# An encoder layer on one core: the first transfers reordered with products of zeros beside them, and one wait of ScalarE placed later

## The chip, the cores and the metric

The kernel runs on one core of a Trainium2 chip. Its engines are TensorE (PE, matrix products and transposes), VectorE (DVE), ScalarE (ACT), GpSimd (POOL) and SyncE (SP); 16 DMA engines move data, fed by queues that SP, ACT and POOL issue to. The metric is the device time of one execution in microseconds (us); lower is better. In the profile q1 is the queue to which SP issues, q10 that of ACT, and q0 that of POOL.

## What is computed

One layer of a bidirectional encoder on 256 tokens of width 2048, in float32: a half-step SwiGLU feed-forward block, a mixer (RWKV-7 in both directions beside differential attention, merged under gates), and a second feed-forward block. Cut to what matters here:

```
def swiglu_ffn(x, w_gu, w_down):
    gate, up = jnp.split(x @ w_gu, 2, axis=-1)
    return (jax.nn.silu(gate) * up) @ w_down

h = x
f = swiglu_ffn(rms_norm(h, ffn1_pre_g), ffn1_w_gu, ffn1_w_down)
h = h + 0.5 * rms_norm(f, ffn1_post_g)
u = rms_norm(h, mix_pre_g)
proj = u @ w_in            # RWKV part, attention part, gate_a, gate_b
...
merged = sigmoid(gate_a) * (y_a @ w_branch_a) + sigmoid(gate_b) * (y_b @ w_branch_b)
```

## The kernel before, in words

Every large product runs over a stream of weight slots. A slot is two blocks of 128 rows by 512 columns of a weight (512 KB). SP loads the slots in order into a ring of four (`raw`, RING = 4, line 494) and loads slot n once `lo_ready` says that slot n-4 has been split. ScalarE rounds a slot to `whi` (L532), VectorE forms the remainder `wlo` (L1026), and TensorE then does twelve products of 512 columns for the slot (L1660 to L1662: three terms, two blocks, two tiles of tokens). The other operand is the activation, turned by TensorE (`transpose_u`, L1724, a product with the identity `ident`), scaled and rounded by ScalarE to `uhi` (`blocks_hi`, L559), with the remainder `ulo` by VectorE (`blocks_lo`, L1065). Slot j needs blocks 2j and 2j+1 of the activation. The order on each engine is written out by hand.

At the start ScalarE issues, in this order: the first 512 columns of x (`x_in[0]`, L650), the identity (`id_in`, L651), the gain of the first norm (`g1_in`, L653, behind a clearing of its rows by VectorE, L1197, `vr_zero`), the other three quarters of x (L655), and the other constants (L656). TensorE waits for identity and gain, turns the gain (L1791), then turns blocks 0 to 3 of x (L1724), and starts slot 0. Between slots it turns further blocks (4 to 7 behind slot 0, two behind each of slots 1 to 4). GpSimd issues fourteen small vectors and four lambda rows (L2188, L2190) as soon as the rows are cleared; TensorE turns the vectors behind slot 8 (L1786), VectorE uses the lambda rows behind slot 12.

About half way, the gates that the mixer's last projection gives are written by ScalarE to a staging tile `gst_g` (L702) and stored by GpSimd to DRAM (`gate_dram`, L2289; `st_out` counts these stores). Behind the last of them the recurrence over 16 units m begins: products `w_products(0)` (L2046), which ScalarE moves out with a minus sign to `wt` (`minus_w`, L920), then `gh_products` (L2061, L2062). The tile `oc`, which `outputs(0)` writes (L933), shares memory with the staging tile; before the change ScalarE waits for all stores of gates ahead of `minus_w(0)` (L906, L907). VectorE has a wait of its own for them at L1544 and L1545, behind `masked_gh(0)`.

Of the kernel before, what the change touches and what calls it, by code (L numbers as in the profile page):

```python
# [36 lines left out]
F32 = mybir.dt.float32  # L37
# [76 lines left out]
def layer(nc, a, out):  # L114
# [101 lines left out]
    with ctx:  # L216
# [98 lines left out]
        id_in, c_in, g1_in, vr_in, par_in = (sem(n) for n in ("id_in", "c_in", "g1_in", "vr_in", "par_in"))  # L315
# [171 lines left out]
        @block.sync  # L487
        def _(sp):
            for p in passes:
                def load(n, i, u, j, p=p):  # L490
                    s = slot_of(p, u, j)
                    if not (isinstance(n, int) and n < RING):
                        sp.wait_ge(lo_ready, n - RING + 1)
                    sp.dma_start(raw[:, s, :, 0:p.width], p.source(i, u, j)).then_inc(landed[s], 16)
                walk(sp, p, load)
            for t in range(NT):
                for c in range(D // CW):
                    cols = slice(c * CW, (c + 1) * CW)
                    sp.wait_ge(h_t[t], 2 * (D // CW) + c + 1)
                    sp.dma_start(out[0, t * P:(t + 1) * P, cols], F2[0][:, t, cols]).then_inc(out_done, 16)  # L500
            sp.wait_ge(out_done, 16 * H_PARTS)
# [15 lines left out]
        def _(act):  # L517
# [132 lines left out]
            act.dma_start(F1[0][:, :, 0:CW], x_cols[:, :, 0:CW]).then_inc(x_in[0], 16)  # L650
            act.dma_start(kc[:, K_ID:K_SEL], consts[:, K_ID:K_SEL]).then_inc(id_in, 16)  # L651
            act.wait_ge(vr_zero, 1)
            act.dma_start(vrows[R_F1:R_F1 + 16, 0, 0:P], rows(ffn[0][0][0])).then_inc(g1_in, 16)  # L653
# [5 lines left out]
            act.wait_ge(vec_copied, 1)  # L659
            ahead(passes[0], [0])  # L660
            blocks_hi(0, R_F1, 0, 4)
# [15 lines left out]
            def x_landed():  # L677
                for c in range(D // CW):
                    act.wait_ge(x_in[c], 16)
# [226 lines left out]
            for b in range(2):  # L906
                act.wait_ge(st_out[b], 16 * 7)  # L907
# [16 lines left out]
            def outputs(m):  # L924

                b, d = m // 2, m % 2
                act.wait_ge(o_mm, m + 1)
                if d and b >= 2:
                    act.wait_ge(gn_cent, b - 1)
                chunks = ps[0:C, 7, :].rearrange("p (c v) -> p c v", c=NC_)  # L930
                dst = (ob[:, b % 2, :] if d else oc[:, b, :]).rearrange("p (k v) -> p k v", v=P)
                for e in range(2):
                    last = nc.scalar.activation(dst[C * e:C * (e + 1), :, :],  # L933
                                                chunks[:, ::-1, :][:, e::2, :] if d else chunks[:, e::2, :], ACT.Copy)
                last.then_inc(o_ready, 1)
# [76 lines left out]
        def _(dve):  # L1012
# [184 lines left out]
            V.memset(vrows[:, 0, 0:256], 0.0).then_inc(vr_zero, 1)  # L1197
            V.memset(sm[:, GNE], GN_EPS)
            V.memset(sm[:, QS], 0.0).then_inc(ht_lo, 2)
            dve.wait_ge(vec_copied, 1)  # L1200
            ahead(passes[0], [0])
            blocks_lo(0, R_F1, 0, 4)
# [4 lines left out]
            def derived_vectors():  # L1207

                dve.wait_ge(vec_copied, 2)
                dve.wait_ge(id_in, 16)  # L1210
# [440 lines left out]
        def _(pe):  # L1651
# [56 lines left out]
            def transpose_u(e, src, nth, k0, k1):  # L1708

                for k in range(k0, k1):  # L1710
                    if nth == 0 and k % (CW // P) == 0:
                        pe.wait_ge(x_in[k // (CW // P)], 16)
# [76 lines left out]
            pe.wait_ge(id_in, 16)  # L1789
            pe.wait_ge(g1_in, 16)  # L1790
            nc.tensor.transpose(ps[:, 7, 0:16], vrows[R_F1:R_F1 + 16, 0, 0:P], ident[0:16, 0:16]).then_inc(vec_t, 1)  # L1791
            transpose_u(0, F1[0], 0, 0, 4)
# [375 lines left out]
        def _(pool):  # L2168
# [16 lines left out]
            pool.wait_ge(vr_zero, 1)  # L2185
            for v, r, n in VECTORS:
                dst = vrows[r % P:r % P + n, 0, (r // P) * P:(r // P) * P + v.shape[-1]]
                pool.dma_start(dst, v).then_inc(vr_in, 16)  # L2188
# [247 lines left out]
```

## Time and profile before

| | |
|---|---|
| time, median of 3 runs | 2343.06 us (2340.78 to 2344.98) |
| time of the profiled execution | 2347.53 us |
| its span | 2345.7 us, so 1.8 us lie around it |
| TensorE busy | 2304.0 us, 98% of the span |
| VectorE, ScalarE, GpSimd busy | 1503.1, 1118.9, 132.2 us |
| moved by DMA | 451.50 MB, 192 GB/s over the span |

An engine's busy time is the time in which at least one of its instructions ran. The profiled execution lies 4.5 us above the median of the runs, so differences are worked out inside it and then taken from the median.

### The profile page before, as it was taken

To read this page: it belongs to the slowest core of one execution; us is meant where nothing else is said; L and a number is where in the kernel's file an instruction comes from. 1 tells how busy PE (TensorE), PEld (TensorE's weight loads), DVE (VectorE), ACT (ScalarE), POOL (GpSimd) and SP (SyncE) were. 2 spreads that over 40 slices of the span, in tenths; PEclk is the share of its full clock that TensorE was granted. 3 is DMA by queue.
4 is the path that set the end of the run, shared out by engine and by line. 5 is a ranking of instruction groups with operands and counts; after the bars stand their busy time and mean duration, and the time that the engine had idled before them with its cause. 6 is when DMAs were issued, how large, how long until landed. Compare 5 with 4: busy or idle time off the path is not lost.

```text
span 2345.7 us, 32544 instructions
## 1 busy us (share of the span) xinstructions
PE 2304.0 (98%) x12195; PEld 1884.8 (80%) x12195; DVE 1503.1 (64%) x2021; ACT 1118.9 (48%) x1504; POOL 132.2 (6%) x209
## 2 busy tenths in 40 slices
PE   8999999999999999999999999999999999999998
PEld 6888888888888777778787877887888888888886
DVE  4666754566756665997974556656666664476665
ACT  5454443444444665554666444445444443444443
POOL 1000000000000101332002210000000000000000
PEclk9999999999999999999999999999999999999999
DMA  7666666666655856668768313675766666666664
GB/s 241 202 192 195 190 195 194 192 195 191 192 195 171 244 168 194 191 200 295 211 211 215 118 56 132 224 242 153 225 194 192 195 193 193 193 193 194 192 195 144
DMA packets 229697, 451.50 MB, mean 192 GB/s; under 512 B 23420, under 2 KB 25744, under 8 KB 228176
## 3 DMA queue, kind: packets, MB, share of 16 engines
q1 hardware_dynamic: 207872, 399.82, 55.9%
q0 software_dynamic: 11600, 45.31, 5.8%
q10 hardware_dynamic: 10112, 4.83, 0.8%
q8 instruction: 75, 1.23, 0.2%
q14 instruction: 38, 0.31, 0.0%
HBM read 427.35 MB, written 22.54 MB: 192 GB/s over the span
## 4 chain that ended last, share of the span: by engine, by line
PE 91%; DVE 4%; DMA 2%; ACT 2%; issue 1%; POOL 0%; ACTq 0%; DVEq 0%; SPq 0%
PE ps L1660 28%; PE ps L1662 27%; PE ps L1661 27%; DMA raw<-in_w_in 2%; DVE wlo L1026 1%; PE ps L2076 1%; PE ps L2020 1%; PE ps L2061 1%; PE ps L2062 1%; PE ps L2021 1%; DVE h L1115 0%; ACT whi L532 0%; PE ps L1885 0%; PE ps L2046 0%; DVE gh L1536 0%
## 5 line engine op out<-in xcount | busy, mean ns | idle before, releaser
L1026 DVE TENSOR_TENSOR wlo<-raw,whi 128x1024 fp32r<-128x1024 f32 (+1 forms) x760 | 930.1, 1229 | 694.2 <-ACT whi L532 689.2
L532 ACT ACTIVATE whi<-raw 128x1024 fp32r<-128x1024 f32 (+1 forms) x760 | 800.8, 1058 | 939.9 <-PE ps L1662 886.3
L1660 PE MATMUL ps<-whi,uhi 128*128 128x512 f32 (+1 forms) x2272 | 897.2, 395 | 8.2 <-DVE ulo L1065 4.1
L1661 PE MATMUL ps<-wlo,uhi 128*128 128x512 f32 (+1 forms) x2272 | 885.3, 390 | 0.0
L1662 PE MATMUL ps<-whi,ulo 128*128 128x512 f32 (+1 forms) x2272 | 885.0, 390 | 0.0
L1660 PEld LDWEIGHTS ps<-whi,uhi 128*128 128x128 f32 x2272 | 427.3, 188 | 106.3 <-issue 11.9
L1662 PEld LDWEIGHTS ps<-whi,ulo 128*128 128x128 f32 x2272 | 427.4, 188 | 89.7
L1661 PEld LDWEIGHTS ps<-wlo,uhi 128*128 128x128 f32 x2272 | 427.8, 188 | 84.1
L1660 PE MATMUL ps<-whi,hthi 128*128 128x512 f32 x704 | 273.9, 389 | 0.0
L1661 PE MATMUL ps<-wlo,hthi 128*128 128x512 f32 x704 | 273.9, 389 | 0.0
L1662 PE MATMUL ps<-whi,htlo 128*128 128x512 f32 x704 | 273.9, 389 | 0.0
L1170 DVE STREAM_TRANSPOSE hr<-hm 32x256 f32<-32x256 f32 x352 | 153.3, 436 | 5.7
L1661 PEld LDWEIGHTS ps<-wlo,hthi 128*128 128x128 f32 x704 | 132.1, 188 | 27.5
L1660 PEld LDWEIGHTS ps<-whi,hthi 128*128 128x128 f32 x704 | 132.1, 188 | 27.5
L1662 PEld LDWEIGHTS ps<-whi,htlo 128*128 128x128 f32 x704 | 132.1, 188 | 27.3
L2195 POOL DMA_DIRECT2D h_dram<-h x1 | 0.7, 748 | 711.6 <-DVE h L1115 711.6
L1536 DVE TENSOR_TENSOR gh<-ps,kc 128x512 f32<-128x512 f32 x32 | 20.6, 686 | 23.8 <-PE ps L2062 23.8
L2076 PEld LDWEIGHTS ps<-sv,gh 128*64 128x64 f32 x448 | 20.3, 136 | 13.4 <-ACT sv L958 6.2
L2061 PE MATMUL ps<-mb,wt 64*128 64x128 f32 x256 | 30.1, 290 | 0.8 <-ACT wt L920 0.8
L1159 DVE SCALAR_TENSOR_TENSOR hm<-ps,sm,sg 128x512 f32<-128x512 f32 x44 | 30.9, 743 | 0.0
L2076 PE MATMUL ps<-sv,gh 128*64 128x64 f32 x448 | 29.1, 234 | 1.3 <-DVE gh L1536 1.3
L559 ACT ACTIVATE uhi<-ps,vec 128x256 fp32r<-128x256 f32 x40 | 16.3, 471 | 26.0 <-PE ps L1724 25.8
(306 smaller groups left out, 1405.9 us busy)
## 6 DMA issues: line engine op xcount, KB each, us to landing
raw<-in_ffn_w_gu SPq DMA_DIRECT2D x352, 512.0 KB, 4.4
raw<-in_ffn_w_down SPq DMA_DIRECT2D x176, 512.0 KB, 4.4
raw<-in_w_in SPq DMA_DIRECT2D x160, 512.0 KB, 4.0
raw<-in_w_out SPq DMA_DIRECT2D x32, 512.0 KB, 4.0
raw<-in_w_branch_a SPq DMA_DIRECT2D x16, 512.0 KB, 4.4
raw<-in_w_branch_b SPq DMA_DIRECT2D x16, 512.0 KB, 5.0
gate_dram<-gst_g POOLq DMA_DIRECT2D x8, 512.0 KB, 5.7
gbuf<-gate_dram POOLq DMA_DIRECT2D x8, 512.0 KB, 5.1
```

The lines of the kernel that those rows point to most:

```text
L532: nc.scalar.activation(whi[:, s, :, 0:p.width], raw[:, s, :, 0:p.width], ACT.Copy).then_inc(hi_ready, 1)
L1026: V.tensor_tensor(wlo[:, s, :, 0:p.width], raw[:, s, :, 0:p.width], whi[:, s, :, 0:p.width].bitcast(F32), ALU.subtract).then_inc(lo_ready, 1)
L1159: last = V.scalar_tensor_tensor(out=hm[:, t, :], in0=ps[:, 2 * gu.pair(1) + t, :], scalar=rstd(e, t), in1=sg[:, t, :], op0=ALU.mult, op1=A ...
L1170: last = V.transpose(dst[:, a], src[:, r])
L1660: mm(o, at, w_, start=(j == 0 and k == 0), stop=False)
L1661: mm(o, at, l_, start=False, stop=False)
L1662: return mm(o, bt, w_, start=False, stop=(j == p.slots - 1 and k == SB - 1))
L2020: mm(o[:, 0:2 * C], beta[r, m, c * C:(c + 1) * C], q[r, at:dd + 1:dd - at, scan_columns(m)], start=True, stop=True)
L2021: last = mm(o[:, 2 * C:4 * C], q[r, at + 2, :], q[r, 0:at + 2:at + 1, :], start=True, stop=True)
L2061: mm(o, wt[r, m % 2, c, :], mb[r, m % 2, c, 0:2 * C], start=True, stop=False)
L2062: last = mm(o, ik[r, c, :], q[r, at:dd + 1:dd - at, scan_columns(m)], start=False, stop=True)
L2076: return mm(ps[rows_, 7, c * P + h * C:c * P + (h + 1) * C], gh[:, m % 2, NC_ * h + c, cols], sv[:, m % 2, c, h * C:(h + 1) * C], start=Tr ...
```

## The change

Three things are changed. First, the opening transfers: the identity goes to SP's queue ahead of the weights, the first quarter of x is cut in two halves of 256 columns (`x_head`, and the rest, still `x_in[0]`), the gain goes between them, and one semaphore `idg_in` counts identity and gain. GpSimd's small vectors and lambda rows now wait until `x_in[0]` has landed. ScalarE and VectorE treat blocks 0 and 1 of the activation ahead of weight slot 0, not behind it. Second, TensorE gets products whose operands and results nobody uses: 8 of 512 columns before it waits for identity and gain, and 4 more behind blocks 0 and 1. Their operand is a part of `F1[2]` (`hthi1`) that VectorE clears first (128x512, a second count of `vr_zero`). Third, ScalarE's wait for the stores of gates moves from ahead of `minus_w(0)` to `outputs(0)`.

```
+            sp.dma_start(kc[:, K_ID:K_SEL], consts[:, K_ID:K_SEL]).then_inc(idg_in, 16)
             for p in passes:
...
-            act.dma_start(F1[0][:, :, 0:CW], x_cols[:, :, 0:CW]).then_inc(x_in[0], 16)
-            act.dma_start(kc[:, K_ID:K_SEL], consts[:, K_ID:K_SEL]).then_inc(id_in, 16)
+            act.dma_start(F1[0][:, :, 0:SB * P], x_cols[:, :, 0:SB * P]).then_inc(x_head, 16)
             act.wait_ge(vr_zero, 1)
-            act.dma_start(vrows[R_F1:R_F1 + 16, 0, 0:P], rows(ffn[0][0][0])).then_inc(g1_in, 16)
+            act.dma_start(vrows[R_F1:R_F1 + 16, 0, 0:P], rows(ffn[0][0][0])).then_inc(idg_in, 16)
+            act.dma_start(F1[0][:, :, SB * P:CW], x_cols[:, :, SB * P:CW]).then_inc(x_in[0], 16)
...
+            blocks_hi(0, R_F1, 0, SB)
             ahead(passes[0], [0])
-            blocks_hi(0, R_F1, 0, 4)
+            blocks_hi(0, R_F1, SB, 4)
...
             for g in range(ZG):
                 act.wait_ge(zs_in[g], ZS_LANDED)
-            for b in range(2):
-                act.wait_ge(st_out[b], 16 * 7)
...
                 act.wait_ge(o_mm, m + 1)
+                if m == 0:
+                    for parity in range(2):
+                        act.wait_ge(st_out[parity], 16 * 7)
...
             V.memset(vrows[:, 0, 0:256], 0.0).then_inc(vr_zero, 1)
+            V.memset(F1[2][:, 0:2, :].bitcast(F32), 0.0).then_inc(vr_zero, 1)
...
+            blocks_lo(0, R_F1, 0, SB)
             ahead(passes[0], [0])
-            blocks_lo(0, R_F1, 0, 4)
+            blocks_lo(0, R_F1, SB, 4)
...
+            def zero_products(n):
+                zeros = F1[2][:, 0:2, :].rearrange("p k t -> p (k t)")
+                for _ in range(n):
+                    mm(ps[:, 3, :], zeros[:, 0:P], zeros, start=True, stop=True)
+
+            pe.wait_ge(vr_zero, 2)
+            zero_products(8)
+            pe.wait_ge(idg_in, 16 * 2)
             nc.tensor.transpose(ps[:, 7, 0:16], vrows[R_F1:R_F1 + 16, 0, 0:P], ident[0:16, 0:16]).then_inc(vec_t, 1)
-            transpose_u(0, F1[0], 0, 0, 4)
+            transpose_u(0, F1[0], 0, 0, SB)
+            zero_products(4)
+            transpose_u(0, F1[0], 0, SB, 4)
...
             pool.wait_ge(vr_zero, 1)
+            pool.wait_ge(x_in[0], 16)
             for v, r, n in VECTORS:
```

In the order of instructions, TensorE at the start of the program, before: the gain, eight transposes (blocks 0 to 3, two each), and the first three products of slot 0.

```order
L1791 MATMUL ps<-kc,f1 128x16
L1724 MATMUL ps<-kc,h1 128x128 x8
L1660 MATMUL ps<-whi,uhi 128x512
L1661 MATMUL ps<-wlo,uhi 128x512
L1662 MATMUL ps<-whi,ulo 128x512
```

The same place after: eight products of zeros stand first and four more in the middle of the transposes; nothing else has moved.

```order
L1801 MATMUL ps<-hthi1 128x512 x8
L1806 MATMUL ps<-kc,f1 128x16
L1733 MATMUL ps<-kc,h1 128x128 x4
L1801 MATMUL ps<-hthi1 128x512 x4
L1733 MATMUL ps<-kc,h1 128x128 x4
L1667 MATMUL ps<-whi,uhi 128x512
L1668 MATMUL ps<-wlo,uhi 128x512
L1669 MATMUL ps<-whi,ulo 128x512
```

ScalarE at the start of the recurrence, before, with the semaphores that each row waits for: `wt` is `minus_w`, `oc` is `outputs(0)`, `sv` moves values and states out.

```order
L702 ACTIVATE gst_g<-ps,sm 128x512
L920 ACTIVATE wt<-ps 128x4x2x64 [waits st_out0,xin_zs_in3,st_out1,xin_zs_in2,w_mm,xin_zs_in1,xin_zs_in0]
L914 ACTIVATE sv<-ps 64x2x128 [waits vt_mm]
L914 ACTIVATE sv<-ps 64x2x128
L920 ACTIVATE wt<-ps 128x4x2x64 [waits w_mm]
L958 ACTIVATE sv<-ps 64x128 [waits s_mm]
L914 ACTIVATE sv<-ps 64x2x128 [waits vt_mm]
L914 ACTIVATE sv<-ps 64x2x128
L958 ACTIVATE sv<-ps 64x128 [waits s_mm] x2
L933 ACTIVATE oc<-ps 64x256 [waits o_mm]
```

After: the two `st_out` have moved from the first row of `wt` to the first row of `oc`, nine instructions further.

```order
L706 ACTIVATE gst_g<-ps,sm 128x512
L922 ACTIVATE wt<-ps 128x4x2x64 [waits xin_zs_in3,xin_zs_in2,w_mm,xin_zs_in1,xin_zs_in0]
L916 ACTIVATE sv<-ps 64x2x128 [waits vt_mm]
L916 ACTIVATE sv<-ps 64x2x128
L922 ACTIVATE wt<-ps 128x4x2x64 [waits w_mm]
L963 ACTIVATE sv<-ps 64x128 [waits s_mm]
L916 ACTIVATE sv<-ps 64x2x128 [waits vt_mm]
L916 ACTIVATE sv<-ps 64x2x128
L963 ACTIVATE sv<-ps 64x128 [waits s_mm] x2
L938 ACTIVATE oc<-ps 64x256 [waits st_out1,st_out0,o_mm]
```

## Rows read from the trace of the kernel before

**Rows 1.** The page: TensorE's busy us, share of the span, instructions.
```profile
PE 2304.0 (98%) x12195; PEld 1884.8 (80%) x12195; DVE 1503.1 (64%) x2021; ACT 1118.9 (48%) x1504; POOL 132.2 (6%) x209
```

**Rows 2.** TensorE's waits: who for whom, total us, times, longest.
```profile
PE ps L1791 <- DMA f<-in_ffn_pre_g: 9.3, 1, 9.3
```

**Rows 3.** Timeline of the first 13 us: start, length, engine, instruction.
```profile
0.75 0.51 ACTq L650 DMA_DIRECT2D h<-in_x  x1
...
0.86 0.27 DVE L1197 MEMSET f<- 128x256 f32 x1 [0.86 <-PEq L2426]
...
1.81 0.44 ACTq L653 DMA_DIRECT2D f<-in_ffn_pre_g  x1
...
5.61 1.28 ACT L658 ACT_TABLE_LOAD   x1 [5.61 <-issue]
...
9.25 0.26 PE L1791 MATMUL ps<-kc,f 16*128 16x16 f32 x1 [9.25 <-DMA f<-in_ffn_pre_g]
...
9.44 1.97 PE L1724 MATMUL ps<-kc,h 128*128 128x128 f32 x8
...
9.76 1.06 ACT L532 ACTIVATE whi<-raw 128x1024 fp32r<-128x1024 f32 x1
...
10.72 1.55 ACT L559 ACTIVATE uhi<-ps,vec 128x256 fp32r<-128x256 f32 x4
...
10.93 1.23 DVE L1026 TENSOR_TENSOR wlo<-raw,whi 128x1024 fp32r<-128x1024 f32 x1 [9.77 <-ACT whi L532]
...
12.99 0.79 PE L1660 MATMUL ps<-whi,uhi 128*128 128x512 f32 x1 [1.59 <-DVE ulo L1065]
```

**Rows 4.** Timeline of the first product, transposes and second product.
```profile
18.28 1.18 PE L1724 MATMUL ps<-kc,h 128*128 128x128 f32 x8
...
19.21 0.48 PE L1660 MATMUL ps<-whi,uhi 128*128 128x512 f32 x1
...
22.04 0.60 PE L1724 MATMUL ps<-kc,h 128*128 128x128 f32 x4
```

**Rows 5.** DMA issues of 0-1, 1-2, 2.2-2.4, 12.1-12.9 us: KB, us to landing.
```profile
raw<-in_ffn_w_gu SPq DMA_DIRECT2D x1, 512.0 KB, 5.8
...
h<-in_x ACTq DMA_DIRECT2D x1, 512.0 KB, 6.5
...
kc<-in_consts ACTq DMA_DIRECT2D x1, 64.0 KB, 7.4
...
f<-in_ffn_pre_g ACTq DMA_DIRECT2D x1, 8.0 KB, 7.3
...
h<-in_x ACTq DMA_DIRECT2D x1, 512.0 KB, 9.5
...
raw<-in_ffn_w_gu SPq DMA_DIRECT2D x1, 512.0 KB, 9.0
```

**Rows 6.** Traffic in 3-4, 4-5, 6-7, 14-15 us: packets, MB, engine share.
```profile
q10 hardware_dynamic: 62, 0.13, 33.7%
...
q10 hardware_dynamic: 83, 0.17, 50.0%
...
q10 hardware_dynamic: 100, 0.07, 24.4%
...
q0 software_dynamic: 29, 0.04, 89.7%
```

**Rows 7.** Timeline of TensorE and ScalarE from 1305 us on.
```profile
1305.72 1.26 ACT L702 ACTIVATE gst_g<-ps,sm 128x512 f32<-128x512 f32 x2 [4.77 <-PE ps L1662]
...
1308.85 1.09 PE L2046 MATMUL ps<-mb,zs 64*64 64x128 f32 x16
...
1310.95 0.60 ACT L920 ACTIVATE wt<-ps 128x512 f32<-128x512 f32 x1 [3.96 <-DMA gate_dram<-gst_g]
...
1311.60 0.50 PE L2061 MATMUL ps<-mb,wt 64*128 64x128 f32 x4 [0.79 <-ACT wt L920]
```

**Rows 8.** Timeline of GpSimd, 34 to 60 us.
```profile
40.01 0.71 POOL L2179 TENSOR_TENSOR sm<-sm 128x2 f32<-128x2 f32 x1 [28.99 <-DVE sm L1038]
```

More of the change, by code:

```diff
@@ L314, in layer @@
         act_link, dve_link, pool_link = sem("act_link"), sem("dve_link"), sem("pool_link")
-        id_in, c_in, g1_in, vr_in, par_in = (sem(n) for n in ("id_in", "c_in", "g1_in", "vr_in", "par_in"))
+        idg_in, c_in, vr_in, par_in = (sem(n) for n in ("idg_in", "c_in", "vr_in", "par_in"))
+        x_head = sem("x_head")
         x_in = [sem(f"x_in{c}") for c in range(D // CW)]
@@ L677, in x_landed @@
             def x_landed():
+                act.wait_ge(x_head, 16)
                 for c in range(D // CW):
@@ L1209, in derived_vectors @@
                 dve.wait_ge(vec_copied, 2)
-                dve.wait_ge(id_in, 16)
+                dve.wait_ge(idg_in, 16 * 2)
                 dve.wait_ge(c_in, 16)
@@ L1710, in transpose_u @@
                 for k in range(k0, k1):
-                    if nth == 0 and k % (CW // P) == 0:
+                    if nth == 0 and k == 0:
+                        pe.wait_ge(x_head, 16)
+                    if nth == 0 and (k == SB or k % (CW // P) == 0 and k):
                         pe.wait_ge(x_in[k // (CW // P)], 16)
@@ L1787, in turn_vectors @@
                 nc.tensor.transpose(ps[:, 4, P:2 * P], vrows[:, 0, P:2 * P], ident).then_inc(vec_t, 1)
-            pe.wait_ge(id_in, 16)
-            pe.wait_ge(g1_in, 16)
+            def zero_products(n):
[5 more added lines that the diff above has]
+            pe.wait_ge(idg_in, 16 * 2)
             nc.tensor.transpose(ps[:, 7, 0:16], vrows[R_F1:R_F1 + 16, 0, 0:P], ident[0:16, 0:16]).then_inc(vec_t, 1)
-            transpose_u(0, F1[0], 0, 0, 4)
+            transpose_u(0, F1[0], 0, 0, SB)
+            zero_products(4)
+            transpose_u(0, F1[0], 0, SB, 4)
             feed_forward(0, F1, ffn1, 0, blocks_beside(0, F1[0], 0) + [
```

## The prediction

> **What bounds the kernel now.** I read the page first: TensorE is busy for 2304.0 of 2345.7 us [rows 1], so it is idle for 41.7 us in all. The second view is TensorE's own waits: the longest by far is the 9.3 us for the gain at the start [rows 2]. So time is won where TensorE waits or runs slowly, and what is won early stays won as long as its weights are there in time. The third view is the timeline of the start. Nothing useful happens on TensorE before 9.25 us, and slot 0 starts at 12.99 [rows 3]. Its twelve products last until 18.28, that is 5.29 us; the twelve of slot 1 run from 19.21 to 22.04, 2.83 us [rows 4]. The eight transposes in front of slot 0 take 1.97 us, the eight behind it 0.93 (18.28 to 19.21) [rows 3, 4]. So TensorE works at about half its pace up to some 18 us. The page prints a full granted clock for these slices; the pace of 0.44 us for a product of 512 columns fits 1.2 GHz, the 0.24 us later 2.4 GHz. Ahead of the rise TensorE had done transposes, stood idle, and streamed from 12.99 on. The fourth view is the timeline at the start of the recurrence: ScalarE could have moved `wt` out at 1309.94, when `w_products(0)` ended, and did so at 1310.95, 4.0 us after its last gate at 1306.98 [rows 7].
>
> **When the first operands land.** Before: the quarter of x is issued at 0.75 and lands after 6.5 us, at 7.25; the identity lands near 8.7 (issued at about 1.3), the gain at 1.81 + 7.3 = 9.11 [rows 3, 5]. The queue is slow to begin: it moves 62 packets of 2 KB in the fourth microsecond and 83 in the fifth, at 50% of 16 engines, hence 8 us / 83 = 96 ns each; in the seventh, mostly 512-byte pieces of the identity, 24.4% for 100 packets give 39 ns [rows 6]. A packet of 1 KB is not in the trace: its price lies between 39 and 96 ns and I take 55. SP's queue, now with 128 small packets first (0.3 us of 16 engines), and ACT's alternate: 96 + 55 = 151 ns for one of each, so 106 packets of `x_head` in a microsecond on 16 engines, not 83. Before, 62 packets by 4.0 and 83 a microsecond put the 256 of the quarter through at 6.3, 1.0 us ahead of their landing. After, with some 80 moved by 4.0, the 256 smaller ones are through at 5.7, `x_head` lands at 6.7, and the gain, 0.4 to 0.5 us behind as it was behind the identity, at 7.2. That is 2.0 us earlier than TensorE's start at 9.25; packets of 96 ns would make it 1.5, of 39 ns 2.3. The 128 packets of the identity on SP's queue are through well before. The table load of ScalarE ends at 6.89 [rows 3] and just misses being the limit.
>
> The Trainium skill ("DMA: Bandwidth & Descriptors", section "Anatomy of one DMA") gives a transfer about 2.0 us plus bytes over 436 GB/s. By that `x_head` would land near 4 us with both queues moving; the trace disagrees, since 512 KB took 6.5 us here. It is rival C below, worked out from rows.
>
> **From there to slot 0.** In the order after, ScalarE does blocks 0 and 1 first (0.39 us each, 1.55 for four), then slot 0 (1.06), and VectorE its remainder (1.23) [rows 3]. At full pace: gain turned at 7.2, block 0 turned at 7.8, both blocks rounded at 8.65, slot rounded at 9.75, remainder at 11.0, slot 0 starts at 11.05. At half pace the transposes cost 0.4 us more: 11.45. The quarter's rest is through 2.4 us behind `x_head` and lands at about 9.1, the four products of zeros in between lie beside ScalarE and VectorE (0.9 or 1.7 us of a gap from 8.2 to 11), so they cost nothing; without that cover they would cost these times. The weights of slot 0 land at 6.5 [rows 5], 0.3 to 0.5 later behind the identity, ahead of 8.65: hidden. The first 8 products of zeros run from about 1.7 (clearing 128x512 takes twice the 0.27 us of 128x256 [rows 3]) for 8 x 0.44 = 3.5 us, to 5.2, ahead of 7.2: hidden too.
>
> **What the zeros are worth.** If TensorE is at full pace when slot 0 starts, the slot takes 2.83 us and not 5.29: 2.46. The trace has no product of zeros, so the bounds are 0 and 2.46. For it: 3.5 us of streaming, then 1.7 us more not long before slot 0, while before nothing but transposes preceded the stream, and the rise came 5.3 us into it. Against it: about 3 us without products stand behind the first burst, and no row shows that products of zeros raise the clock at all. I take the upper end, because TensorE streams in front of slot 0 where it had only turned blocks and stood idle, and a stream is what preceded the rise in the one row that shows it. The Trainium skill ("TensorE: Matmul & The Clock Gate", Part 4) says that the full rate does not engage for transposes. The trace disagrees on the pace: eight took 0.93 us behind the stream against 1.97 before it; by the page my eight early transposes stay slow and the forecast is 0.4 us worse.
>
> Sum at the start: 12.99 - 11.05 = 1.94, plus 2.46, is **4.4 us**, read where slot 1 starts (14.8, not 19.2). The next operands hold: the second quarter of x lands near 2.3 + 9.5 = 11.8 [rows 5], needed at 13.9.
>
> **What is moved out of the way.** GpSimd's eighteen issues began behind the clearing (1.13) [rows 3] and were over at 40.01 - 28.99 = 11.02 [rows 8], so they take at most 9.9 us. Begun at 9.1 they end by 19.0 and, at the 7.3 us that the gain took [rows 5], have landed by 26.3. The vectors are needed behind slot 8, not before 14.8 + 8 x 2.83 = 37.4. GpSimd itself idles for 28.99 us before its next work, of which this uses 8. Hidden; if the cover were gone, each late microsecond would be one of TensorE.
>
> **The gates.** `wt` done at 1310.57 and not 1311.55. TensorE was idle in front of L2061 (1311.60) for 0.79 us, the rest of the wait lay beside its other products. Gain: **0.8 us**, between 0 (if VectorE's chain ends last) and 1.0. Behind ScalarE's wait were queued `minus_w(0)` and `values(0)`, for which TensorE waits. The wait at its new place costs nothing: the store was in at 1310.9, and `outputs(0)` comes behind `gh_products(0)` (1311.60) and the whole of unit 0 [rows 7]; were it late, `minus_w(2)` would be queued behind it next. VectorE's own wait for the stores stays where it is, behind `gh_products(0)` too.
>
> **Sum:** 4.4 + 0.8 = 5.2 us: the profiled execution from 2347.5 to 2342.3, the median from 2343.06 to **2337.9**.
>
> **The rivals.**
> - *A: as above*, 2337.9. Chance 0.45.
> - *B: the clock does not rise for zeros, or falls again in the gap.* Slot 0 starts at 11.45 and takes 5.29: 1.54 + 0.8 = 2.3, so 2340.7. For it: the rise in the trace needed the long stream. Chance 0.31.
> - *C: the transfers land early.* With half the bytes in front of it the gain could be there by 5; then the table load (6.89) holds ScalarE, block 0 is rounded from 6.95, slot 0 starts at 10.25, and with the fast clock the gain is 2.74 + 2.46 + 0.8 = 6.0: 2337.1. Against it: the slow first microseconds. The Trainium skill's page on DMA, cited above, would have it so. Chance 0.11.
> - *D: the start brings nothing.* The gain lands at 8.8 (packets of 1 KB costlier than those of 2 KB, or a later begin of the queue) and the clock is slow as before: slot 0 at 13.05. The gates alone give 0.8: 2342.3. Chance 0.08.
> - *E: slower, by late weights.* GpSimd's loads now fall in 15 to 25 us, when slots 4 to 6 arrive. In 14-15 us 29 of their packets held the engines for 89.7% of the time [rows 6], and slot 4, issued near 12.2, took 9.0 us [rows 5]. After the change slot 4 is issued at about 11.1 and TensorE needs it at 14.8 + 3 x 2.83 + 2 x 0.47 (four transposes) = 24.2, behind ScalarE's 1.06, VectorE's 1.23 and its two blocks at some 0.4 each, 3.2 in all with the gaps. So it costs from a landing at 21.0 on, and the whole gain is lost at 26.2: it would have to take 15.1 us. By 9.0 us it is in at 20.1. Slower by 5 us needs 20 us to land: 2348. Chance 0.05.
>
> **How the numbers follow.** The likeliest is A: 2337.9. About 0.2% (4.7 us) is what a measurement of this kernel can tell from no change; the three runs alone span 4.2 us, so I allow 1.3 us to either side of a median. A lies 0.5 beyond the bound, so six tenths of it count as faster, eight tenths of C, a tenth of B: 0.27 + 0.09 + 0.03, and 0.03 for gains at the start above my bounds: 0.42. Slower: E and a stray of D, 0.06. The same: 0.52. The range goes from C less 1.3, 2335.8, to D, 2342.3; A alone would be 2336.6 to 2339.4.
>
> **What the profile after would show.** Right: L1801 eight times from 1.7 us, L1806 near 7.2, slot 0 at 11.0 with twelve products in 2.8 us, slot 1 at 14.8, no wait of TensorE for weights up to 40 us; L922 begins within 0.1 us of the end of `w_products(0)`, and no idle time stands in front of `gh_products(0)`. Wrong: slot 0 in 5.3 us (B), L1806 behind 8 us (D) or ahead of 6 (C), a wait of ScalarE for `raw` near 20 to 27 us (E). The prediction as a whole fails if TensorE waits anew somewhere behind slot 1 and gives the 4.4 us back.

## The result: faster by 0.29 to 0.48%, 8.4 us where 5.2 were forecast

| | before | after |
|---|---|---|
| median, same chip | 2344.56 us (2340.78 to 2348.46, 6 runs) | 2336.11 us (2333.49 to 2337.25, 6 runs) |
| profiled execution, its span | 2347.53, 2345.7 us | 2336.86, 2335.1 us |

The ratio after to before is 0.9961, 95% interval 0.9952 to 0.9971. The measured median lies inside the range given, but most of the chance stood on "the same", and the gain is 3.2 us larger than the sum. The profiled execution of the kernel before lies 3.0 us above its median here, that of the kernel after 0.8, so the two spans are 10.6 us apart where the medians are 8.4.

The page after has TensorE idle for 32.1 of 2335.1 us, where it was 41.7 [rows 1]; the products of zeros count as work in the 2303.0:

```profile
PE 2303.0 (99%) x12207; PEld 1883.9 (81%) x12207; DVE 1503.2 (64%) x2022; ACT 1119.6 (48%) x1504; POOL 133.5 (6%) x209
```

In TensorE's waits after, nothing is left of the 9.3 us for the gain [rows 2]:

```profile
PE ps L1667 <- DVE ulo L1070: 2.5, 2, 1.5
...
PE ps L1801 <- DVE hthi L1203: 1.7, 1, 1.7
...
PE ps L1988 <- ACT amt L861: 1.6, 1, 1.6
```

The timeline of the start after, to be held against [rows 3, 4]:

```profile
1.27 0.47 ACTq L654 DMA_DIRECT2D f<-in_ffn_pre_g  x1
...
1.73 3.78 PE L1801 MATMUL ps<-hthi 128*128 128x512 f32 x8 [1.73 <-DVE hthi L1203]
...
4.68 1.28 ACT L660 ACT_TABLE_LOAD   x1 [4.68 <-issue]
5.45 0.28 PE L1806 MATMUL ps<-kc,f 16*128 16x16 f32 x1
5.66 1.11 PE L1733 MATMUL ps<-kc,h 128*128 128x128 f32 x4
...
6.43 1.49 PE L1801 MATMUL ps<-hthi 128*128 128x512 f32 x4
...
8.77 0.66 PE L1733 MATMUL ps<-kc,h 128*128 128x128 f32 x4 [0.85 <-DMA h<-in_x]
...
9.64 0.47 PE L1667 MATMUL ps<-whi,uhi 128*128 128x512 f32 x1 [0.21 <-DVE wlo L1031]
...
12.45 1.03 PE L1733 MATMUL ps<-kc,h 128*128 128x128 f32 x8
...
13.24 0.47 PE L1667 MATMUL ps<-whi,uhi 128*128 128x512 f32 x1
```

Slot 1 starts at 13.24 and not 19.21: 6.0 us, where 4.4 were forecast. The first group of transposes is still slow (1.11 us for four), the second is fast (0.66), and slot 0 runs for 2.81 us: TensorE's pace rose beside the second group of zeros.

The issues after, at 0.7 to 1.3 us (KB, us to landing), against [rows 5]:

```profile
h<-in_x ACTq DMA_DIRECT2D x1, 256.0 KB, 3.7
kc<-in_consts SPq DMA_DIRECT2D x1, 64.0 KB, 3.1
f<-in_ffn_pre_g ACTq DMA_DIRECT2D x1, 8.0 KB, 4.1
```

So the gain is there at 1.27 + 4.1 = 5.4 us, not at the forecast 7.2.

**Where the 10.6 us between the two profiled spans came from.** I follow the same row of both traces. Up to the first product with `wup` (932.4 and 926.2) the lead stays at 6.0 to 6.2 us. At the first turn of `rb` (1176.6 and 1171.1) it is 5.5, at the last (1300.0 and 1290.1) it is 9.9, at `gh_products` (1311.60 and 1300.92) it is 10.7, and there it stays. These are the two lines by source, before and then after:

```profile
L1869 PE MATMUL ps<-lwa,wup x32: 376/428/480, 932.4 to 1066.4; 64*128 64x256 f32 x32
L1978 PE MATMUL ps<-kc,rb x16: 270/272/328, 1176.6 to 1300.0; 128*128 128x128 f32 x16
```

```profile
L1886 PE MATMUL ps<-lwa,wup x32: 376/428/480, 926.2 to 1060.3; 64*128 64x256 f32 x32
L1995 PE MATMUL ps<-kc,rb x16: 270/272/330, 1171.1 to 1290.1; 128*128 128x128 f32 x16
```

So 6.0 us came from the start, 0.5 was given back before 1171, 4.4 came from a place that the change doesn't touch, and 0.8 from the gates. In the middle TensorE, before, stood idle and then ran slowly (timeline; the eight products with `xin` take 2.06 us):

```profile
1256.95 0.66 PE L1978 MATMUL ps<-kc,rb 128*128 128x128 f32 x4 [3.59 <-DVE rb L1431]
1257.54 2.06 PE L1948 MATMUL ps<-xin 64*128 64x256 f32 x8
```

After, the same two rows, with 1.14 us for the eight:

```profile
1250.13 0.66 PE L1995 MATMUL ps<-kc,rb 128*128 128x128 f32 x4 [1.45 <-DVE rb L1438]
1250.72 1.14 PE L1965 MATMUL ps<-xin 64*128 64x256 f32 x8
```

The windows of 1240 to 1262 us (TensorE busy, count, granted clock, DMA share, GB/s), before and after:

```profile
1240.00:1262.00 22.00, 18.34 (x202) 0.90 1.03 243
```

```profile
1240.00:1262.00 22.00, 20.20 (x330) 1.00 1.02 288
```

How the 4.4 us divide: between the first and the last turn of `rb` TensorE was busy for 117.95 of 123.4 us before and for 114.67 of 119.0 after, with 1026 and 1024 instructions on record. So 1.1 us of it is less idle time, and 3.3 us is the same work at a faster pace (mean granted clock 0.97 and 1.00). The one wait of 3.59 us became two, 1.6 us for `amt` and 1.45 for `rb`.

At the gates ScalarE now follows the product at once, and no idle time stands in front of L2078, against [rows 7]:

```profile
1299.03 1.09 PE L2063 MATMUL ps<-mb,zs 64*64 64x128 f32 x16
...
1300.23 0.60 ACT L922 ACTIVATE wt<-ps 128x512 f32<-128x512 f32 x1 [3.07 <-PE ps L2063]
...
1300.92 0.50 PE L2078 MATMUL ps<-mb,wt 64*128 64x128 f32 x4
```

### The profile page after: what moved, and what is told of

Its sections match the earlier page's. It is cut to its first block, busy times and chain, and to the rows that moved or that the text cites. A ratio compares the mean times of both kernels' runs of the same rounds, so it can differ in the third digit from the quotient of the medians.

```text
span 2335.1 us, 32570 instructions
## 1 busy us (share of the span) xinstructions
PE 2303.0 (99%) x12207; PEld 1883.9 (81%) x12207; DVE 1503.2 (64%) x2022; ACT 1119.6 (48%) x1504; POOL 133.5 (6%) x209
## 4 chain that ended last, share of the span: by engine, by line
PE 91%; DVE 4%; DMA 2%; ACT 2%; issue 1%; POOL 0%; ACTq 0%; DVEq 0%; SPq 0%; POOLq 0%
PE ps L1667 28%; PE ps L1669 27%; PE ps L1668 27%; DVE wlo L1031 1%; PE ps L2037 1%; DMA raw<-in_w_in 1%; PE ps L2093 1%; PE ps L2078 1%; PE ps L2038 1%; PE ps L2079 1%; DMA xin<-dif_dram 1%; DVE h L1120 0%; DMA n_dram<-nst 0%; PE ps L2063 0%; DVE gh L1543 0%
## 5 line engine op out<-in xcount | busy, mean ns | idle before, releaser
L2078 PE MATMUL ps<-mb,wt 64*128 64x128 f32 x256 | 30.1, 291 | 0.0
L732 ACT ACTIVATE ybuf<-ps 128x256 f32<-128x256 f32 (+1 forms) x28 | 10.8, 384 | 38.4 <-PE ps L1831 38.4
```

The lines of the kernel that those rows point to most:

```text
L2078: mm(o, wt[r, m % 2, c, :], mb[r, m % 2, c, 0:2 * C], start=True, stop=False)
```

## The experiments

The table has every profiled execution. "zt" is the time that GpSimd waits for the store of `zt` to land, "stall" TensorE's longest single wait at 1225 to 1265 us (for `rb`, but for `amt` in start_only, after and late_heads), "stretch" the time from the first product with `wup` to the last turn of `rb`, "gates" the idle time ahead of `gh_products` that is due to `wt`. The ratio is to the kernel before on the same chip, with its 95% interval. In late_heads the stretch ends at a turn that was itself moved, so it can't be held against the others.

| kernel | ratio | slot 0, slot 1 start | zt | stall | stretch | gates |
|---|---|---|---|---|---|---|
| before | | 12.99, 19.21 | 10.6 | 3.6 | 367.6 | 0.8 |
| before_again | one execution | 12.74, 19.15 | 10.2 | 3.7 | 367.3 | 0.9 |
| idle_at_end | 1.0001 (0.9991 to 1.0010) | 12.74, 18.38 | 10.6 | 4.2 | 367.3 | 0.6 |
| gate_only | 0.9996 (0.9987 to 1.0005) | 12.68, 18.66 | 10.2 | 3.7 | 367.5 | 0 |
| order_only | 0.9983 (0.9974 to 0.9992) | 9.64, 14.85 | 10.7 | 4.0 | 366.7 | 0.8 |
| order_gates | 0.9982 (0.9973 to 0.9991) | 10.13, 15.98 | 10.1 | 3.6 | 367.0 | 0 |
| second_zeros | 0.9984 (0.9975 to 0.9993) | 9.80, 13.94 | 10.1 | 3.2 | 365.5 | 0 |
| first_zeros | 0.9975 (0.9965 to 0.9985) | 9.72, 14.60 | 9.1 | 2.4 | 365.2 | 0 |
| zeros_only | 0.9997 (0.9988 to 1.0006) | 12.97, 17.22 | 9.1 | 1.9 | 361.3 | 2.4 |
| zeros_again | 0.9991 (0.9983 to 1.0000) | 12.86, 17.11 | 9.2 | 2.0 | 364.2 | 2.9 |
| idle_at_start | 0.9999 (0.9991 to 1.0008) | 12.92, 18.57 | 9.3 | 2.2 | 364.1 | 2.0 |
| idle_start_gates | 0.9989 (0.9980 to 0.9998) | 12.90, 18.53 | 9.3 | 2.2 | 366.1 | 0 |
| start_only | 0.9982 (0.9973 to 0.9991) | 9.55, 13.16 | 9.0 | 2.2 | 364.9 | 2.2 |
| after | 0.9961 (0.9952 to 0.9971) | 9.64, 13.24 | 9.0 | 1.6 | 363.9 | 0 |
| after_again | 0.9969 (0.9957 to 0.9981) | 9.67, 13.30 | 9.1 | 1.9 | 364.1 | 0 |
| identity_behind | 0.9974 (0.9965 to 0.9983) | 12.12, 16.71 | 9.0 | 2.2 | 362.0 | 0 |
| early_vectors | 0.9971 (0.9955 to 0.9986) | 9.77, 13.40 | 9.2 | 2.3 | 363.5 | 0 |
| late_heads | 0.9969 (0.9957 to 0.9981) | 10.84, 14.49 | 8.8 | 1.6 | 368.3 | 0 |
| idle_30 | one execution | 14.28, 20.24 | 9.0 | 2.2 | 366.6 | 2.6 |
| idle_60 | one execution | 17.43, 22.86 | 9.1 | 2.0 | 366.5 | 0.6 |

### The parts of the change

start_only is the changed kernel with the gates' wait where it was; gate_only is the kernel before with this wait moved; order_only is start_only without the twelve products of zeros; zeros_only is the kernel before with the clearing, the 8 zeros ahead of the wait for the identity and 4 behind block 1. The edit that start_only takes back:

```
+            for b in range(2):
+                act.wait_ge(st_out[b], 16 * 7)
...
-                if m == 0:
-                    for parity in range(2):
-                        act.wait_ge(st_out[parity], 16 * 7)
```

> The change without its third part: ScalarE waits for the stores of gates ahead of minus_w(0), as before. Theory 1 (the start gives 6.0 us, the gates 0.9, and the rest of the 8.4 us is a stall in the middle that comes and goes with the execution): 6 to 7 us under the kernel before, about 1 above the changed one, and TensorE idle 0.8 us in front of gh_products(0). Theory 2 (the gates' wait is worth much more, since it moves what follows): 4 us under the kernel before or less.

gate_only has the opposite of this edit on the kernel before:

```
-            for b in range(2):
-                act.wait_ge(st_out[b], 16 * 7)
...
+                if m == 0:
+                    for parity in range(2):
+                        act.wait_ge(st_out[parity], 16 * 7)
```

> The kernel before with only ScalarE's wait moved to outputs(0). Theory 1: 0.9 us at gh_products(0), so the time is 0 to 2 us under the kernel before, inside what can be told. Theory 2: 3 us or more under it.

order_only takes out of start_only:

```
-            pe.wait_ge(vr_zero, 2)
-            zero_products(8)
...
-            zero_products(4)
```

> The new order of transfers and of blocks 0 and 1, with no product of zeros and the gates' wait as before. Theory 1: the gain of the norm lands near 5.4 us and slot 0 starts near 9.9, at half pace for its 5.3 us, so slot 1 starts near 15.9: 3.3 us under the kernel before. Theory 2 (the zeros do nothing, the clock rises early because the stream begins early): slot 0 in 2.8 us, 6 us under it.

zeros_only adds to the kernel before:

```
+            V.memset(F1[2][:, 0:2, :].bitcast(F32), 0.0).then_inc(vr_zero, 1)
...
+            pe.wait_ge(vr_zero, 2)
+            zero_products(8)
...
-            transpose_u(0, F1[0], 0, 0, 4)
+            transpose_u(0, F1[0], 0, 0, SB)
+            zero_products(4)
+            transpose_u(0, F1[0], 0, SB, 4)
```

> The kernel before with the twelve products of zeros at their places and the transfers in the old order: the first eight end near 5.5 us and the gain lands at 9.1. Theory 1 (products of zeros raise the clock, and it holds through the gap): slot 0 at 12.9 in 2.8 us, 2.5 us under the kernel before. Rival (the clock falls again in the 4 us without products): slot 0 in 5.3 us or in between, 0 to 1 us under it.

The transfers' order alone brings slot 1 forward from 19.21 to 14.85, and the zeros another 1.6 us to 13.24. That is one execution: order_gates, further down, begins with the same instructions, and its slot 1 starts at 15.98, so by that one the order gives 3.2 us and the zeros 2.7. The start itself moves between executions that begin with the same instructions: slot 0 starts at 9.55 to 9.67 us in start_only, after and after_again, but at 10.84 in late_heads, where its weights landed later. The timeline of order_only shows what the zeros save. Slot 0 starts at the same 9.64 us, but a product takes 0.43 us up to about 12.9 and 0.23 from there on; before, the slow pace reached to some 18 us [rows 4]:

```profile
9.64 0.78 PE L1666 MATMUL ps<-whi,uhi 128*128 128x512 f32 x1
...
11.93 0.63 PE L1668 MATMUL ps<-whi,ulo 128*128 128x512 f32 x1
12.35 0.63 PE L1666 MATMUL ps<-whi,uhi 128*128 128x512 f32 x1
...
13.60 0.39 PE L1667 MATMUL ps<-wlo,uhi 128*128 128x512 f32 x1
```

In zeros_only slot 0 takes 3.46 us, between the 2.8 of Theory 1 and the full 5.3, as the rival allowed, and slot 1 starts 2.0 us earlier than before. The median shows nothing that can be told from no change (0.9997, then 0.9991).

In medians the parts don't add up. start_only gives 4.8 us (2340.12 against 2344.88), gate_only nothing that its runs can tell, both together 8.4. The waits show one reason. In start_only the middle is 2.7 us shorter than before, and the gates' wait takes 1.4 us of that back: TensorE stands 2.2 us and not 0.8 ahead of L2077. The store itself takes longer. GpSimd issues it at the same distance behind the last gate (5.24 us of idle time in both), but before ScalarE goes on 3.7 us after the issue (1307.29 to 1310.95) and in start_only 5.1 us. The issue before, then issue and `wt` in start_only, and TensorE's wait there:

```profile
1307.29 0.71 POOL L2289 DMA_DIRECT2D gate_dram<-gst_g  x1 [5.24 <-ACT gst_g L702]
```

```profile
1298.40 0.71 POOL L2306 DMA_DIRECT2D gate_dram<-gst_g  x1 [5.24 <-ACT gst_g L706]
...
1303.49 0.60 ACT L924 ACTIVATE wt<-ps 128x512 f32<-128x512 f32 x1 [5.39 <-DMA gate_dram<-gst_g]
```

```profile
PE ps L2077 <- ACT wt L924: 2.2, 1, 2.2
```

Over the ten traces in which the wait is still ahead of `minus_w(0)`, TensorE stands 0.6 to 0.9 us where ScalarE goes on 3.4 to 3.8 us after the issue (before, before_again, idle_at_end, order_only, idle_60), and 2.0 to 2.9 us where that takes 4.8 to 5.8 us (start_only, zeros_only, zeros_again, idle_at_start, idle_30). The slower store comes with the shorter stall in all of these but idle_60. Why the store takes longer there is open.

### How much each group of zeros does

first_zeros leaves the group of four out of the changed kernel, second_zeros the group of eight; both keep the moved gates' wait.

```
-            zero_products(4)
```

> The changed kernel with the first eight products of zeros and without the four behind blocks 0 and 1. Theory 1 (the first eight bring the rise, and the gap of 4 us without products from 5.5 to 9.6 does not undo it): slot 0 in 2.8 us, time as the changed kernel within 1 us. Theory 2 (the four complete it or hold it): slot 0 at half pace for some or all of its 5.3 us, 1 to 2.5 us above the changed kernel.

```
-            zero_products(8)
```

> The changed kernel without the first eight products of zeros; the four behind blocks 0 and 1 stay. Theory 1 (it is the first burst that raises the clock ahead of slot 0): slot 0 at half pace for 3 to 5.3 us, slot 1 at 14 to 15.5 us, 1.5 to 2.5 us above the changed kernel. Rival (the four suffice): slot 0 in 2.8 us, time of the changed kernel.

With the order and no zeros slot 1 starts at 14.85 to 15.98, with the eight at 14.60, with the four at 13.94, with both at 13.24. The eight alone raise the pace, but it falls in the gap behind them: in first_zeros the second group of transposes waits 2.45 us and then takes 0.96 us, and slot 0 with its twelve products lasts 4.1 us. Here is that kernel's timeline:

```profile
8.80 0.96 PE L1733 MATMUL ps<-kc,h 128*128 128x128 f32 x4 [2.45 <-DMA h<-in_x]
```

### The same kernels again, and the middle

These are the changed kernel, the kernel before and zeros_only, unchanged.

> The changed kernel once more. Theory 1 (the stall of TensorE in front of the turned heads near 1250 us depends on the execution): 7 to 9 us under the kernel before; TensorE idles between 0 and 4 us there, and where it is over 3.5 us its next products run at half pace. Theory 2 (the change itself took the stall away, since all that follows the start lies at other distances): the stall is again no more than 2 us at one place.

> The kernel before once more, for its trace. Theory 1: the wait in front of the turned heads differs from the 3.6 us of the first trace by a microsecond or more, or is split in two. Theory 2: 3.6 us again and half pace behind it. The start as in the first trace: slot 0 near 13.0, slot 1 near 19 us.

> The kernel before with the twelve products of zeros, once more: its first profile was 2341.7 us, the fastest of its eleven runs, whose median was 2344.3. If the clock holds through the gap of 3.7 us only at times, this profile shows slot 0 in 5.3 us or in between, and the median is again 0 to 1.5 us under the kernel before. If the first was typical: slot 0 in 3.5 us and 3 us or more under it.

The stalls repeat in the second trace of each program: 3.6 and 3.7 us, 1.6 and 1.9, 1.9 and 2.0. The slow pace behind them does not come in every execution, though. In the trace of the kernel before, of seven stretches that cover the span, the granted clock is below 1.00 only in that from 1200 to 1300 us. Its 112 executions beside the experiments have a mean granted clock of 0.997 in 68 cases, with 2346.1 us on average, and of 0.999 in 18, with 2341.7. Both traces of this kernel are of the first kind; the twelve executions of the changed kernel have 0.998 or 0.999. So a part of the 8.4 us may be that the changed kernel runs at the lower clock less often; no run tells how much.

late_heads moves the heads' turns one slot later in the changed kernel:

```
-T_LATE, PV_LATE, HEADS_LATE = 5, 6, 9
+T_LATE, PV_LATE, HEADS_LATE = 5, 6, 10
```

> The changed kernel with the turning of the attention heads one weight slot later on TensorE and ScalarE (HEADS_LATE from 9 to 10). Theory 1 (TensorE stands in front of L1995 for VectorE's norm of the heads, which is behind late weights): the idle time there goes, and the kernel is 1 to 3 us under the changed one. Rival (the late weights themselves hold TensorE one slot later): the idle time moves to L1667 and the time stays.

TensorE's waits of late_heads at 1225 to 1265 us show that the idle time moved to other places, and the time is after_again's (0.9969), so Theory 1 fails:

```profile
PE ps L1988 <- ACT amt L861: 1.6, 1, 1.6
PE ps L1977 <- ACT yts L878: 1.6, 1, 1.6
```

What moves it from kernel to kernel? Two kernels add twelve small transposes of 16 columns that nobody reads to the kernel before, once at TensorE's end (there into `ps[:, 7, 0:16]`), once ahead of slot 0 (in the gap there, so slot 0 isn't later):

```
+            for _ in range(12):
+                nc.tensor.transpose(ps[:, 3, 0:16], ident[0:16, :], ident[0:16, 0:16])
```

> The kernel before with twelve idle transposes of 16 columns at the very end of TensorE's program, where VectorE ends last. All four traces without products of zeros show the store of z1t landing after 10.2 to 10.7 us, weights up to 7.4 us late and a stall of 3.6 to 4.0 us near 1250 us; all six with them show 9.0 us and a stall of 1.4 to 2.4. Theory 1 (the length of TensorE's program, by where things come to lie in memory, sets this): 9.0 us and a short stall here too, time 2 to 4 us under the kernel before. Theory 2 (it is the place of TensorE's instruction fetches within the program, or chance): as the kernel before, 10.2 us or more.

> The kernel before with the same twelve idle transposes ahead of weight slot 0, in TensorE's gap from 11.4 to 13.0 us. Both as long as and as far shifted as with the products of zeros, but with no rise of the clock and no time won at the start. Theory 1 and the theory of fetches both expect 9.0 us and the short stall; if it is the time won at the start, or chance, 10.2 us or more and the time of the kernel before.

At the end they leave the store's wait and the stall as they were, at the start they shorten both as the zeros do. The median does not move with either (1.0001 and 0.9999). TensorE's longest wait at 1225 to 1265 us in idle_at_start, beside which ScalarE's longest for weights is 5.6 us:

```profile
PE ps L1980 <- DVE rb L1431: 2.2, 1, 2.2
```

And in idle_at_end, with 7.6 us for the weights:

```profile
PE ps L1978 <- DVE rb L1431: 4.2, 1, 4.2
```

The chain: `norm_heads` (`rb`) is queued on VectorE behind the remainder of a slot whose weights are late, while GpSimd's store of `zt` and its loads of z share the DMA engines with them. GpSimd's timeline shows the store itself, in the kernel before and then in idle_at_start:

```profile
1220.84 0.54 POOL L2322 DMA_DIRECT2D z1t_dram<-zt  x1
...
1232.69 2.15 POOL L2326 DMA_DIRECT2D z1t<-z1t_dram  x2 [10.60 <-DMA z1t_dram<-zt]
```

```profile
1220.60 0.54 POOL L2324 DMA_DIRECT2D z1t_dram<-zt  x1
...
1231.20 2.15 POOL L2328 DMA_DIRECT2D z1t<-z1t_dram  x2 [9.34 <-DMA z1t_dram<-zt]
```

What else is in the traffic there is one packet of 16 KB of an instruction queue. In the kernel before it falls in 1222 to 1223 us, beside the store; in idle_at_start in 1215 to 1216, 5 us ahead of it. Traffic of those microseconds, before and idle_at_start:

```profile
q0 software_dynamic: 71, 0.35, 84.8%
...
q8 instruction: 1, 0.02, 5.5%
```

```profile
q0 software_dynamic: 4, 0.02, 4.4%
...
q8 instruction: 1, 0.02, 5.5%
```

In the seven traces with no instruction or only four added ahead the packet falls within some 2 us of the issue of the store, on either side; in the other thirteen it falls some 4 us or more ahead of it.

The shorter stall alone is not what makes the middle shorter. Seven traces have a granted clock of 1.00 in 1240 to 1262 us, and their stretch is 361.3 to 364.2 us. In the twelve others that can be compared the clock is 0.77 to 0.97 and the stretch 364.9 to 367.6, also in three whose stall is only 2.0 to 2.2 us (idle_start_gates, idle_30, idle_60: 366.1 to 366.6).

### The two factors crossed

order_gates is the changed kernel without any zeros (order_only's edit on it). idle_start_gates is idle_at_start with gate_only's edit.

> The changed kernel without its twelve products of zeros; the gates' wait is moved. Theory K (the middle depends on how many TensorE instructions stand ahead of it, because a 16 KB packet of the instruction queue then falls beside or ahead of the store of zt): no instruction is added, so the store of zt should again need over 10 us of waiting (10.68 in order_only), TensorE should stand some 4 us ahead of the products at 1250, and the moved wait should take away the 0.8 us of idle time ahead of the gated outputs, all that is left of it while the middle stalls: a median of about 2339.2 us. Theory S (each part has its own price, whatever the rest): 2.6 us for the gates' wait as between start_only and the changed kernel, so 2337.4 us, and a stall of 1.5 to 2.4 us in the middle.

> The kernel before, with twelve small idle transposes in TensorE's program ahead of slot 0 and with the gates' wait moved. Theory K: the store of zt waits about 9.3 us, the stall in the middle is about 2.2 us as in idle_at_start (3.6 to 4.2 us before), and nothing takes its gain back at the gates, where idle_at_start stood 2.0 us for ScalarE: 1.7 us from the middle and 0.8 from the gates, a median of about 2342.5 us against 2345.1. Theory S: idle_at_start and gate_only each gave nothing that the runs can tell, so together they give nothing either: 2344.7 to 2345.3 us.

Both medians miss Theory S's numbers by more than Theory K's: order_gates has 2341.35 us (K 2339.2, S 2337.4) and idle_start_gates 2341.57 (K 2342.5, S 2344.7 to 2345.3). With no instruction added, moving the wait moves the ratio by 0.01 to 0.04% (1 to 0.9996, 0.9983 to 0.9982), which the runs can't tell from nothing. With twelve it is worth about 0.1% of 2345 us or more (0.9999 to 0.9989, 0.9982 to 0.9961 and 0.9969). The profiles agree in the column of the gates. The intervals are as wide as these steps, so it is the waits that carry this reading, not the medians. The stretch of idle_start_gates, 366.1 us, is only 1.4 shorter than gate_only's; the clock of 1240 to 1262 us was granted at 0.87 there, where idle_at_start had 1.00. Its trace is of its slowest execution, 2345.10 us, where the ten others took 2340.0 to 2342.1.

### Packet or mere number

The edit is idle_at_start's, with 60 and with 30 transposes:

```
-            for _ in range(12):
+            for _ in range(60):
```

> The kernel before with sixty small idle transposes ahead of slot 0 (they end some 5 us later than slot 0 could begin, so slot 1 starts at about 24 us; only the middle is compared). Theory K, by phase: the packet of the instruction queue stood within 2 us of the issue of the store of zt with no instruction added, 5 to 6 us ahead of it with twelve; packets are 28 to 33 us apart here, so sixty move them by about one such distance and a packet again falls within some 2 us of the store. Its wait is then over 10 us, TensorE's stall at 1250 is 3.5 us or more, and from the first product with wup to the last transpose of rb of the heads it is about 367 us. Rival R (any added instructions help, or what matters is that TensorE runs something ahead of slot 0): the wait is 9.0 to 9.4 us, the stall about 2.2 us, the stretch 364 to 366 us.

> The kernel before with thirty small idle transposes ahead of slot 0. Theory K, by phase: the packets stand about 15 us away from the store of zt on either side, so its wait is at most 9.4 us, the stall at 1250 is about 2 us and the stretch from the first product with wup to the heads' last transposes 364 to 366 us, unless the packet then falls on the 2 MB store of z ahead of it and delays what follows; then the wait is over 10 us too. Rival R (any added instructions help): 9.0 to 9.4 us and about 2.2 us as well. Rival N (chance, no tie to the program): either value, whatever the packet's place.

Neither brought the packet back to the store: it fell in 1210 to 1211 us in idle_60, 14 us ahead of the store at 1225.22, and in 1211 to 1212 in idle_30, 10 us ahead of that at 1221.26. Both waited 9.0 to 9.1 us for the store and stalled for 2.0 to 2.2. That fits the packet's place and the mere presence of instructions alike. The stretch fits neither: 366.5 and 366.6 us, where at most 366 was expected with such waits and stalls, with a granted clock of 0.96 and 0.92 in 1240 to 1262 us. For the store's wait chance is out: over the 20 profiled executions of the table it is 10.1 us or more wherever none or four products were added ahead, and 9.3 or less wherever eight or more instructions were. Beside the stretch, the step of my expectation that failed is how far sixty instructions move the packet.

### Why the gain landed early

identity_behind sends the identity from ScalarE's queue behind the head of x; early_vectors takes out GpSimd's new wait.

```
-            sp.dma_start(kc[:, K_ID:K_SEL], consts[:, K_ID:K_SEL]).then_inc(idg_in, 16)
...
+            act.dma_start(kc[:, K_ID:K_SEL], consts[:, K_ID:K_SEL]).then_inc(idg_in, 16)
```

```
-            pool.wait_ge(x_in[0], 16)
```

> The changed kernel with the identity's transfer back on ScalarE's queue, issued behind the head of x and ahead of the gain. If the gain landed at 5.39 us and not at the predicted 7.2 only because 320 KB less stood ahead of it in its queue (it now follows 256 KB), 64 KB more ahead of it should cost about 0.3 to 0.6 us: the gain lands by 6.0, slot 0 starts at 10.2 to 10.3 and the median is 2337.0 to 2338.0. If the queue that issues matters (the identity's own queue is what gives the early landing), the gain lands later than 6.5 us and slot 0 starts at 11 or later: about 2338.5 us or more.

> The changed kernel without GpSimd's wait for the first stretch of x: its issues of the small vectors begin as early as before the change. If this wait keeps the small rows out of the way of the first transfers, the gain and the two pieces of x land later (gain after 5.8 us, slot 0 after 10.1 us) and the median rises by 0.5 to 1.5 us over the changed kernel's; if the wait is of no use, the gain lands at 5.4, slot 0 starts at 9.6 to 9.7 and the median is within 1 us of 2337.

The queue matters. With the identity behind, every first transfer is later (issues of 0.7 to 1.9 us in identity_behind):

```profile
h<-in_x ACTq DMA_DIRECT2D x1, 256.0 KB, 5.2
kc<-in_consts ACTq DMA_DIRECT2D x1, 64.0 KB, 5.6
...
f<-in_ffn_pre_g ACTq DMA_DIRECT2D x1, 8.0 KB, 6.1
```

Even the head of x, which has the same 256 KB and nothing ahead of it, lands at 5.95 and not 4.45 us. The traffic of the third microsecond goes with it, in the kernel before, in identity_behind and in the changed kernel:

```profile
q1 hardware_dynamic: 66, 0.14, 72.1%
q10 hardware_dynamic: 6, 0.01, 5.1%
```

```profile
q1 hardware_dynamic: 48, 0.10, 82.7%
q10 hardware_dynamic: 1, 0.00, 0.3%
```

```profile
q10 hardware_dynamic: 159, 0.16, 52.8%
q1 hardware_dynamic: 101, 0.06, 28.2%
```

Where weights in 2 KB packets stand first in SP's queue, they hold the engines for 72 to 83% of that microsecond, and ScalarE's queue moves 6 packets or 1. Where the identity in 512-byte pieces stands first, ScalarE's queue moves 159. Whether it is the small packets of the identity or the later start of the weights behind it, no run separates. early_vectors changes nothing at the start (gain turned at 5.44, slot 0 at 9.77): GpSimd's new wait is of no use here.

The later start of identity_behind, 3.5 us at slot 1 (16.71 against 13.24), cost only 1.1 us of the span (2336.2 against 2335.1), and the ratios, 0.9974 against 0.9961 and 0.9969, have intervals that overlap. At the first `wup` product it is 2.8 us (929.0 against 926.2), and the stretch from there is 1.9 us shorter than the changed kernel's. So a part of any lead at the start is taken back before the middle is over.

## Why the prediction was off, step by step

- **The bound** was right: TensorE's waits and its slow pace. The time came from such places, 6.0 us of 10.6 at the start.
- **"the gain ... at 7.2" failed, mis-sized by 1.8 us.** It came at 5.4. The price of a 1 KB packet was right (55 ns taken; 159 packets at 52.8% of 16 engines are 53 ns each), but the queue's begin was left as before ("some 80 moved by 4.0"): it moved 159 packets in the third microsecond alone. With the weights at the head of SP's queue in place of the identity it moved 1 (identity_behind). ScalarE's table load moved ahead too (end at 5.96, not 6.89), as ScalarE's issues did, so slot 0 started at 9.64 and not 11.05, 1.4 us earlier than forecast. The outcome is rival C's, its reason is not: not half the bytes ahead in the queue, since in identity_behind the head of x, with nothing ahead of it, landed 1.5 us later. The Trainium skill ("DMA: Bandwidth & Descriptors", section "Anatomy of one DMA") states about 2.0 us plus bytes over 436 GB/s for a transfer on GpSimd's path. Put to ScalarE's head of x that is an estimate of 2.6 us after the issue; the trace has 3.7, and 3.1 for the 64 KB of the identity, where I had 5.9 for the head (a landing at 6.7).
- **"What the zeros are worth", 2.46 us.** Slot 0 did run in 2.81 us, so they raise the pace and hold it. But part of that comes without them: in order_only the pace rose at 12.9 us, inside slot 0. Against that kernel they are worth 1.6 us, against order_gates, which begins with the same instructions, 2.7, so my 2.46 lies between. The order, for which I had 1.94, is worth 4.4 or 3.2.
- **The gates, "0.8 us, between 0 ... and 1.0".** 0.8 is what it gave in the profiled pair. The upper bound was wrong: it was read from one execution, in which ScalarE went on 3.7 us after the store's issue. In five other traces that took 4.8 to 5.8 us, and the same wait costs 2.0 to 2.9.
- **"what is won early stays won as long as its weights are there"** is the step that failed by most. The sum gives everything between slot 1 and the gates nothing; 0.5 us of the lead was given back up to 1171 us, and 4.4 were won behind it, 1.1 of them idle time and 3.3 the pace, which before was the slow one behind a stall for `rb`. I had read the waits of the whole and stopped at the first; the 3.6 us of L1978 stood third in that view. That the stall hangs on instructions added ahead is shown by idle_at_start against idle_at_end (2.2 and 4.2 us); the packet of the instruction queue as its means is only argued, and when the lower clock comes behind a stall is not settled.
- **Hidden things were hidden:** GpSimd's late vectors, the second quarter of x and the wait at `outputs(0)` cost nothing. Rival E did not happen; ScalarE did wait for slot 3's weights near 18 us, and TensorE did not.

What stays open is what delays the store of `zt` and that of the gates, and how much of the 8.4 us (7.2 in after_again) comes from the lower clock in the middle, which most executions of the kernel before have and some don't.

## What to carry to other kernels

At a program's start, try the small transfer that is needed first at the head of the queue that carries the bulk: here the other queue's first transfer then landed 1.5 us earlier. Don't take the length of a wait on a transfer in one execution for its upper bound: here the same transfer took 1 to 2 us longer in other programs. Before adding up parts, look at what each of them does to the waits of the others. Look for the longest idle time in every stage, not only in the stage that the change touches: adding idle instructions at either end of a program tells whether it hangs on what stands ahead of it. Split what a stage gains into idle time and pace, and hold the granted clock of the traced execution against those of the untraced ones.

## What the runs showed of the hardware

- TensorE's pace rose beside products of zeros. Four transposes took 1.11 us behind eight of them in the changed kernel and 0.66 us in first_zeros, whose instructions up to there are the same, and 0.66 behind all twelve.
- It fell in or behind gaps. In first_zeros the full pace was lost over a gap of 2.45 us; in the middle, gaps of 3.2 to 4.2 us came with a granted clock of 0.77 to 0.92 in 1240 to 1262 us, and gaps of 2.0 to 2.4 us with anything from 0.87 to 1.00. The 1.45 us of the changed kernel left it at 1.00. At the start the page prints 1.00 though the pace is that of 1.2 GHz, so there only the length of an instruction tells.
- With twelve idle transposes ahead of slot 0 a store's wait 1200 us later was 9.3 us and TensorE's stall 2.2; with twelve at the end of the program they were 10.6 and 4.2, in the kernel before 10.2 to 10.6 and 3.6 to 3.7.
- A 512 KB store that nothing of the change touches, issued at the same distance behind its data, held ScalarE for 3.4 to 3.8 us after its issue in five traces and for 4.8 to 5.8 in five others.
